# Memory keys and values of layer 0 in plain fp32, and the rows of x ahead of the small S5 quantities

### What is the reference?

```python
def rmsnorm(x, g):
    y = x * lax.rsqrt(jnp.mean(x * x, axis=-1, keepdims=True) + EPS)
    return y * g

def memory_cross_attention(h, mem, wq, wkv, wo):      # 4 heads of 64
    q = (h @ wq).reshape(b, l, 4, 64)
    k, v = jnp.split(mem @ wkv, 2, axis=-1)
    s = einsum('bhlm', q, k) * 64 ** -0.5
    return (softmax(s) @ v) @ wo

for i in range(2):                                     # x: 256 x 1024
    hn = rmsnorm(x, norm_mix[i])
    proj = hn @ w_in[i]
    ...
    x = x + merged @ w_o[i]
    x = x + memory_cross_attention(rmsnorm(x, norm_xattn[i]), rmsnorm(mem, norm_mem[i]), ...)
    x = x + peer_ffn(rmsnorm(x, norm_ffn[i]), ...)     # 8 heads, 16 of 16384 experts each
return rmsnorm(x, norm_final)
```

### What does the change do?

The scaled, transposed memory of layer 0 is kept in fp32 in `mem32`, the first 128 rows copied by ScalarE and the others by VectorE. Keys and values of layer 0 are one fp32 matmul for each product, straight from `ring`, and units 0 to 3 are not split; the ring's refill of these units waits for TensorE. VectorE makes squares and rows of x before `s5_small`; the squares' elementwise results go to two PSUM banks (`junk`) instead of `xn`. ScalarE takes the root for x before the sine of the angles. Layer 1 is unchanged.

```diff
--- before.py
+++ after.py
@@ -169,6 +169,7 @@
 
         memN = cut(arena, 0, TT, D)
         memT0 = cut(arena, 2048, KT, SEQ)
+        mem32 = cut(arena, 4096, KT, SEQ)
         qxT = cut(arena, 0, 2, SEQ)
         scx, pTx = cut(arena, 1024, TT, XH, SEQ), cut(arena, 3072, TT, XH, TT * P)
 
@@ -232,7 +233,7 @@
 
         ms_ready, root_ready = sig("ms_ready", 4, 1), sig("root_ready", 4, 1)
         xn_ready = sig("xn_ready", 8, 2)
-        xT_full, hi_made, hT_ready = sig("xT_full", 16, 4), sig("hi_made", 14, 4), sig("hT_ready", 12, 4)
+        xT_full, hi_made, hT_ready = sig("xT_full", 16, 4), sig("hi_made", 14, 2), sig("hT_ready", 12, 2)
         hT32_late = sig("hT32_late", 2)
 
         tile_done = sig("tile_done", 7)
@@ -243,7 +244,7 @@
         max_ready, exp_ready, p_ready = sig("max_ready", 2), sig("exp_ready", 2), sig("p_ready", 2)
         pT_full, pT_ready = sig("pT_full", 6), sig("pT_ready", 6)
         o_full, oT_ready = sig("o_full", 2), sig("oT_ready", 2)
-        memT_in, hm_ready, wdt_ready = sig("memT_in", 16), sig("hm_ready", 1, 1), sig("wdt_ready", 1)
+        memT_in, hm_ready, wdt_ready = sig("memT_in", 16), sig("hm_ready", 1), sig("wdt_ready", 1)
         wdt_rounded = sig("wdt_rounded", 1)
         memT_made, memT_out = sig("memT_made", 0), sig("memT_out", 0)
 
@@ -302,7 +303,7 @@
             for L in range(depth):
                 for n in range(UNITS):
 
-                    if n in WHOLE:
+                    if n in WHOLE or (L == 0 and n < U_UQKVX):
                         sp.wait_ge(unit_used.sem, unit_used.at(L, n + 1))
                     else:
                         sp.wait_ge(lo_ready.sem, lo_ready.at(L, split_no(n) + 1))
@@ -508,8 +509,24 @@
             nc.tensor.sem_inc(row_used.sem, 4)
             pe.wait_ge(const_in.sem, 16)
             transposes(lambda k: k, xT_full)
-            memory_keys()
-            memory_values()
+            for i in range(2):
+                pe.wait_ge(unit_in[i].sem, 16)
+                for kt in range(KT):
+                    if i == 0 and kt % 4 == 0:
+                        pe.wait_ge(hi_made.sem, kt // 4 + 1)
+                        pe.wait_ge(hT_ready.sem, kt // 4 + 1)
+                    m = nc.tensor.matmul(PJ[J_XK][:, i * SEQ:(i + 1) * SEQ], ring[:, i, kt * P:(kt + 1) * P],
+                                         mem32[:, kt, :], start=(kt == 0), stop=(kt == KT - 1))
+                m.then_inc(unit_used.sem, 1)
+            for tt in range(TT):
+                for kt in range(KT):
+                    if tt == 0 and kt % 4 == 0:
+                        pe.wait_ge(unit_in[2 + kt // 4].sem, 16)
+                    m = nc.tensor.matmul(PJ[J_XV][:, tt * SEQ:(tt + 1) * SEQ], mem32[:, kt, tt * P:(tt + 1) * P],
+                                         ring[:, 2 + kt // 4, (kt % 4) * SEQ:(kt % 4 + 1) * SEQ], start=(kt == 0),
+                                         stop=(kt == KT - 1))
+                    if tt == TT - 1 and kt % 4 == 3:
+                        m.then_inc(unit_used.sem, 1)
             pe.wait_ge(memT_made.sem, 4)
 
             def peer_query(L, h, half, first=False):
@@ -856,14 +873,20 @@
                 A((kxT, vx)[j], PJ[j][:, :].rearrange("p (a b) -> p a b", a=2), ACT.Copy).then_inc(proj_free[j].sem, 1)
 
             norm_root(1, 1)
-            norm_hi(lambda k: k, pr("g_mem"), b_hi)
-            for n in range(RING):
-                memory_hi(n, lambda s, k: s.at(0, k))
             for half in range(2):
-                for tt in range(TT):
-                    act.wait_ge(hT_ready.sem, 2 * half + tt + 1)
+                act.wait_ge(xT_full.sem, 2 * half + 1)
+                for k in range(4):
+                    kt = 4 * half + k
+                    i = A(mem32[:, kt, 0:P], M[half][:, k * P:(k + 1) * P], ACT.Copy, scale=pr("g_mem")[:, kt:kt + 1])
+                i.then_inc(hi_made.sem, 1)
+            nc.scalar.sem_inc(hi_ready.sem, RING)
+            for tt in range(TT):
+                for half in range(2):
+                    if tt == 1:
+                        act.wait_ge(hT_ready.sem, half + 1)
                     A(memT0[:, 4 * half:4 * half + 4, tt * P:(tt + 1) * P], M[2 * tt + half][:, :].rearrange(
                         "p (i t) -> p i t", i=4), ACT.Copy).then_inc(memT_made.sem, 1)
+            norm_root(ms_ready.at(0, 1), 1)
             s5_angles(1)
             for j in (J_XK, J_XV):
                 memory_out(j, lambda s, k: s.at(0, k))
@@ -888,7 +911,8 @@
                     src = PJ[j % 2][:, :] if len(n) == 2 else PJ[j % 2][:, :].rearrange("p (a b) -> p a b", a=n[1])
                     A(out, src, func, **kw).then_inc(proj_free[j % 2].sem, 1)
 
-                norm_root(ms_ready.at(L, 1), 1)
+                if L > 0:
+                    norm_root(ms_ready.at(L, 1), 1)
                 norm_hi(lambda k: xT_full.at(L, k), pr("g_mix"), hT32, (0,))
 
                 def turns(c):
@@ -1209,14 +1233,23 @@
             dve.wait_ge(par_in.sem, 16)
             dve.wait_ge(mem_in.sem, 16)
             norm(memN, 1)
-            norm_T(lambda k: k, pr("g_mem"), hi=b_hi, lo=b_lo)
-            dve.drain()
-            V.tensor_copy(eid[:, 3:4], layer_base).then_inc(hm_ready.sem, 1)
-            for n in range(RING):
-                memory_lo(n, lambda s, k: s.at(0, k))
-            s5_small()
+            for half in range(2):
+                dve.wait_ge(xT_full.sem, 2 * half + 2)
+                for k in range(4):
+                    kt = 4 * half + k
+                    i = TS(mem32[:, kt, P:2 * P], M[2 + half][:, k * P:(k + 1) * P], pr("g_mem")[:, kt:kt + 1], None,
+                           ALU.mult)
+                i.then_inc(hT_ready.sem, 1)
+            nc.vector.sem_inc(lo_ready.sem, RING)
             dve.wait_ge(const_in.sem, 16)
             dve.wait_ge(x_in.sem, 16)
+            for tt in range(TT):
+                V.tensor_tensor_reduce(out=junk, in0=x[:, tt, :], in1=x[:, tt, :], scale=1.0, scalar=0.0,
+                                       op0=ALU.mult, op1=ALU.add, accum_out=ssq[:, tt:tt + 1])
+                dve.drain()
+            mean_squares()
+            norm_rows(x, root_ready.at(0, 1))
+            s5_small()
 
             def routing_halves(h, tt):
 
@@ -1351,9 +1384,9 @@
                 if not more:
                     peer_added(L, 1)
 
-            norm_sums(x)
             for L in range(depth):
-                norm_rows(x, root_ready.at(L, 1))
+                if L > 0:
+                    norm_rows(x, root_ready.at(L, 1))
                 def fractions(c):
 
                     dve.wait_ge(phi_ready.sem, phi_ready.at(L, c + 1))
```

### Where does the old version spend its time?

How to read it: one execution, slowest core, us unless ns; L and a number is a source line. 1 busy time by engine, 2 the same in 40 slices (tenths; PEclk the granted TensorE clock), 3 DMA queues, 4 the chain that set the end, 5 groups by cost and what they waited for, 6 DMA issues and landing times.

```text
span 2172.8 us, 26301 instructions
## 1 busy us (share of the span) xinstructions
PE 1806.6 (83%) x7490; PEld 1095.8 (50%) x7490; DVE 1527.7 (70%) x3151; ACT 984.3 (45%) x2371; POOL 902.1 (42%) x646
## 2 busy tenths in 40 slices
PE   5999997488788788787889999874888888788886
PEld 5868996344244244332458699863343343343332
DVE  5895385676877876867758934846777777778765
ACT  5447443344444444444444464442444444444443
POOL 1016765134344444344410176832444444444462
PEclk9999999789999999999999999986999999999999
DMA  4334443199999999999933443514999999999997
GB/s 179 116 129 137 153 165 126 65 422 421 422 422 422 422 422 422 422 421 420 395 107 116 135 151 132 184 47 178 421 421 421 422 422 422 422 422 422 419 412 299
DMA packets 103429, 655.95 MB, mean 302 GB/s; under 512 B 11440, under 2 KB 11440, under 8 KB 35504
## 3 DMA queue, kind: packets, MB, share of 16 engines
q0 software_dynamic: 73728, 536.90, 59.5%
q1 hardware_dynamic: 29616, 117.98, 15.9%
HBM read 652.74 MB, written 2.10 MB: 301 GB/s over the span
## 4 chain that ended last, share of the span: by engine, by line
PE 19%; DVE 11%; DMA 11%; issue 3%; ACT 2%; DVEq 2%; POOL 2%; ACTq 0%; POOLq 0%
DMA arena<-in_table,idx 11%; PE psum L545 8%; PE psum L404 3%; DVE psum L1313 2%; PE psum L405 2%; PE psum L406 2%; POOL arena L352 1%; PE psum L403 1%; DVE arena L1504 1%; ACT gates L1064 1%; DVE xn L1117 1%; PE psum L416 1%; DVE arena L1471 0%; ACT small L1061 0%; PE psum L719 0%
## 5 line engine op out<-in xcount | busy, mean ns | idle before, releaser
L545 PE MATMUL psum<-arena,gates 128*128 128x512 f32 x2048 | 1004.1, 637 | 264.6 <-ACT gates L1064 263.9
L352 POOL DMA_INDIRECT arena<-in_table,idx x512 | 600.3, 1173 | 815.2 <-PE psum L545 602.9
L1313 DVE CUSTOM_DVE_ANT_0 psum<-arena,xn 128x1024 f32<-128x1024 f32 x512 | 631.7, 1234 | 290.1 <-DMA arena<-in_table,idx 258.0
L545 PEld LDWEIGHTS psum<-arena,gates 128*128 128x128 f32 x2048 | 387.3, 200 | 848.6 <-ACT gates L1064 485.4
L371 POOL TENSOR_TENSOR w_lo<-ring,w_hi 128x1024 fp32r<-128x1024 f32 x112 | 290.9, 2613 | 352.7 <-ACT w_hi L881 352.2
L1059 ACT ACTIVATE small<-small 128x1 f32<-128x1 f32 x512 | 102.7, 201 | 558.8 <-DVE small L1313 558.3
L404 PE MATMUL psum<-h_hi,w_hi 128*128 128x256 f32 x800 | 240.4, 300 | 3.0 <-DVE h_lo L1163 2.9
L405 PE MATMUL psum<-h_lo,w_hi 128*128 128x256 f32 x800 | 226.7, 283 | 0.0
L406 PE MATMUL psum<-h_hi,w_lo 128*128 128x256 f32 x800 | 226.6, 283 | 0.0
L1064 ACT ACTIVATE gates<-const,small 128x128 f32<-128x128 f32 x512 | 205.6, 402 | 36.4 <-issue 0.9
L881 ACT ACTIVATE w_hi<-ring 128x1024 fp32r<-128x1024 f32 x112 | 118.0, 1065 | 115.8 <-PE psum L406 93.1
(11 more groups left out here) (299 smaller groups left out, 2123.3 us busy)
## 6 DMA issues: line engine op xcount, KB each, us to landing
ring<-in_units SPq DMA_DIRECT2D x176, 512.0 KB, 3.5
zs<-in_wq SPq DMA_DIRECT2D x16, 1024.0 KB, 8.9
arena<-in_table,idx POOLq DMA_INDIRECT x512, 12.8
par<-in_par SPq DMA_DIRECT2D x2, 799.0 KB, 6.4
arena<-in_mem SPq DMA_DIRECT2D x1, 1024.0 KB, 6.5
x<-in_x SPq DMA_DIRECT2D x1, 1024.0 KB, 8.6
memT_scratch<-arena SPq DMA_DIRECT2D x1, 1024.0 KB, 5.0
uT<-in_g_ffn SPq DMA_DIRECT2D x2, 512.0 KB, 6.0
```

The costliest lines, as they stand in the source:

```text
L352: pool.indirect_dma_start(out=rows[:, k % SLOTS, :], out_offset=None, in_=table_d, in_offset=bass.IndirectOffsetOnAxis(ap=idx[:, tt, k:k + ...
L545: m = nc.tensor.matmul(M[2 * tt + half][:, :], diag[:, k % 4, :], rows[:, k % SLOTS, D + half * HALF:D + (half + 1) * HALF], start=(first ...
L1313: V.tensor_tensor_reduce(out=junk, in0=rows[:, s, 0:D], in1=xn[:, tt, :], scale=1.0, scalar=0.0, op0=ALU.mult, op1=ALU.add, accum_out=act_ ...
```

### How fast was the old version?

| what | value |
|---|---|
| time, median of 3 | 2175.98 us (2174.82 to 2177.22) |
| profiled execution | 2174.57 us, its span 2172.8 us |
| granted clock, mean | 0.935 |
| TensorE busy | 1806.6 us, 83% |
| VectorE busy | 1527.7 us, 70% |
| TensorE idle ahead of the first memory product | 4.4 us, for w_lo (L1191) |
| TensorE idle ahead of the transposes of x | 3.6 us, for xn (L1136) |
| granted clock 12:20, 20:23, 23:31 us | 0.97, 0.51, 1.00 |

### What did the forecast say?

It took a VectorE and TensorE chain to bound the start until about 40 us: 9.2 us earlier at layer 0's first matmul, 2 us more behind, less the unseen, gave 10.5 us gain: 2165.5 us, range 2162.5 to 2169.5 us.

### Faster or slower?

New time over old: 0.9957, so close to no change.

The kernel with the change takes 2167.13 us (median of 6 runs, 2165.3 to 2169.09); before takes 2176.6 us in the same runs (2174.82 to 2177.91). The ratio is 0.9957, interval 0.9947 to 0.9968: 9.5 us less. The profiled execution took 2167.82 us.

The account below looks back on a forecast made before the run.

Parts of the forecast that it names:

- a chain of VectorE and TensorE: Until about 40 us, ahead of layer 0: only these two engines set the time, and everything later follows from data.
- 9.2 us at the first projection: Layer 0's first matmul: it moves from 40.04 to about 30.8 us once the splits are gone.
- 2 us behind it: After layer 0's first matmul: half clock costs about 1.6 us, but GpSimd's 2.0 us wait and the slow stretch vanish.
- 0.7 us for what it could not see: Deduction from the summed gains, worded only as "less what I can't see", leaving a gain of 10.5 us.
- 32 matmuls of 221 ns: TensorE's memory products ahead of layer 0: plain matmuls taking 7.1 us, from 15.6 to about 23 us.
- 4 us of slack: TensorE ahead of layer 0: transposes of x done about 26.5 us, then some 4 us idle until about 30.8 us.
- a block of 8.1 us: VectorE's small S5 quantities, after the rows of x: from 21.5 to 29.6 us, before four scaled copies.
- a new idle of TensorE of some 4 us: Ahead of layer 0's first matmuls: they may then run at half clock, costing about 1.6 us.
- the 2.0 us wait for GpSimd's tiles gone: TensorE behind layer 0's first matmuls: the 2.0 us wait vanishes.
- the slow stretch behind: 16 matmuls after the wait for GpSimd's tiles: the slowness vanishes, where they took 5.31 instead of 3.5 us.
- The strongest way to slower: Clock stays low through 128 plain matmuls up to 74 us: costs 28 us, about 2193 us; slower had chance 0.02.

### Why was the prediction right, and which step of it missed?

**The main cause.** The 9.5 us (2176.6 to 2167.13 us) come from taking the splits of memory and of four weight units out of the stretch ahead of layer 0. With plain fp32 memory products and the small S5 quantities back at their old place, ahead of the rows of x, the kernel took 2166.46 us against 2175.18 us (ratio 0.9959, 0.9948 to 0.9969), like the whole change with 0.9957 (0.9947 to 0.9968). With the splits kept and only the order of VectorE's and ScalarE's work changed it took 2173.03 us, ratio 0.9992 (0.9982 to 1.0003); its trace shows some 3 us won, but beside plain fp32 the order adds nothing. The kernel with the old place kept one small part of the new order, ScalarE's root for x ahead of the sine, worth some 0.5 us there by an estimate from its rows. In the traces the 80 rows that follow the S5 inputs start at 46.70 us instead of 56.40 us, 9.7 us earlier, and the first gather at 416 us still has 9.5 us of it.

**Where the 9.7 us are.** These are times from start to start in the two traces. TensorE starts memory at 15.41 instead of 19.95 us, since it no longer waits for VectorE to split weights: 4.54 us won. Memory itself takes 14.72 us instead of 13.06 us: 1.66 us lost. The idle of 3.60 us before the transposes of x is gone. The transposes take 1.91 us at the full clock instead of 3.43 us at half: 1.52 us won. A wait of 0.43 us is new. That is 4.54 - 1.66 + 3.60 + 1.52 - 0.43 = 7.57 us at the first projection. TensorE's wait for GpSimd's tiles shrinks from 2.05 to 1.53 us (0.5 us), which brings the 8.0 us at the tiles. Behind them 16 rows take 3.62 us instead of 5.31 us at a clock that was partly half: 9.7 us in all.

**The direction: right. The size: near, in part by luck.** The prediction said that the stretch ahead of layer 0 is a chain of VectorE and TensorE that everything later follows, and gave a gain of 10.5 us, 2165.5 us; the gain was 9.5 us and the time 2167.13 us. The 10.5 us were 9.2 us at the first projection, 2 us behind it, less 0.7 us for what it could not see. Measured were 7.6 us at the projection and 2.1 us behind it. That the 0.7 us went the right way is luck.

**The step that missed: what a plain fp32 product costs.** The prediction took the memory products as 32 matmuls of 221 ns, 7.1 us, done at about 23 us, and so gave TensorE 4 us of slack ahead of layer 0. They take 14.7 us and end at 30.1 us. A row of the projection said x32, and that was read as 32 products; it is 2 tiles of 8 products, 16 in all, and each product is two rows of the trace. From start to start a row takes 216 ns (32 of them from 23.22 to 30.13 us), so a product of 128x256 takes 432 ns. Three fp32r matmuls take 3 x 120 = 360 ns at the same clock. Plain fp32 is thus the dearer form on TensorE, and it wins here only because it needs no split. The Trainium skill, "FP8 and Floating Point Precision", section "TensorE Precision Notes", gives true fp32 four passes through the array; 432 ns against 120 ns for one reduced-precision matmul is 3.6 times, which is near it.

**A second miss: the small S5 quantities.** The prediction moved them as a block of 8.1 us. At their new place they took 9.7 us, 21.5 to 31.2 us, because GpSimd's memset of 1.80 us starts on the same signal, the rows of x: an operation on 128x16 elements beside it took 1.82 instead of 0.17 us. With the memset moved to 12.6 us (and half of the products of the memory values left out) it took 0.17 us, and the later marks stood 1.7 us earlier. The Trainium skill, "SBUF — State Buffer", section "Who interferes with whom", says that VectorE in its two-port modes and GpSimd contend for one pair of ports, and that whoever issues first holds it for the whole instruction while the other blocks; the 1.82 us beside a memset of 1.80 us agrees.

**Why the two misses together cost 1.6 us at the projection.** The prediction had TensorE through the transposes of x at 26.5 us, VectorE through the small quantities at 29.6 us and the first projection at 30.8 us; measured were 32.0, 31.1 and 32.47 us. The two chains now meet. With the small quantities back ahead of the rows of x, VectorE had nothing to do for 1.81 us but wait for the transposes, and began its first copy 1.08 us after they began; in the change that moment is 31.21 us, and VectorE came from the small quantities at 31.20 us. With half of the values' products left out, TensorE was through 4.3 us earlier and then idle for 4.51 us, and the projection still started at 32.23 us, 0.2 us earlier like the first transposes of that run. So either miss alone would have cost nearly the same 1.6 us, an estimate from these rows. That their sizes met is chance.

**Behind the projection: 2 us as predicted, by another way.** The prediction expected a new idle of TensorE of some 4 us and half clock behind it (1.6 us lost), the 2.0 us wait for GpSimd's tiles gone, and with it the slow stretch behind (1.8 us). In fact the idle is 0.43 us, and the clock was granted 1.00 behind it: the 32 rows took 7.14 against 7.07 us, nothing lost. The wait for GpSimd stayed, 0.5 us shorter, and the slow stretch did go (1.7 us). The two errors cancel. The wait stays because the tiles don't hang on TensorE: they follow VectorE's last copy and the small operations behind it, which begin at 33.28 instead of 41.28 us. So with half of the values' products left out the half clock did come (8.83 instead of 7.14 us for the 32 rows), and the shorter wait for GpSimd swallowed it.

**The other side.** The strongest way to slower was that after the new idle the clock would stay low through 128 rows of matmuls. It did not happen: it was granted 1.00 in all stretches read between 31 and 56 us. The long idle that this needed was missing too. Where half of the values' products were left out there was one, of 4.51 us; the clock was 0.50 from 34 to 36 us and 1.00 again from 38 us.

### What carries over to other kernels?

Splitting an operand also costs the engines that split: where TensorE waits for the splits, a form that is 20% dearer on TensorE (432 against 360 ns) can still be the faster one, as here. Count products from the source, not from the count of a row, before a duration is multiplied: a plain fp32 product was two rows here. When work moves in an engine's order, look at what other engines start on the same signal.

### What did the runs show of the hardware that was not expected?

- A plain fp32 product of 128x256 is two rows, each 221 ns long and 216 ns from start to start, while an fp32 transpose of 128x128 is one row: 16 of them in 1.91 us at the full clock, 3.59 us at half (38 to 40 us of the kernel before, granted 0.50).
- A memset of GpSimd of 1.80 us held a VectorE operation on 128x16 elements for 1.82 us, in the change and in the kernel that kept the splits and changed only the order; the same operation took 0.17 us with the memset elsewhere. Scaled copies out of PSUM were not lengthened beside it: in the kernel before, four of them started 0.48 us before the memset of 37.27 to 39.07 us ended and took 1.13 us, as the next four did without it.
- Idles of TensorE of 2.05 us (the kernel before) and of 1.95 us (half of the values' products left out, memset early) were followed by half clock; ones of 1.53 us (the change) and 1.54 us (plain fp32 with the old place of the small quantities) were not.
- The granted clock of the profile reads 1.00 from the start of the kernel, yet the 16 transposes of memory took 3.65 us in every trace, as long as those of x at 0.50 (3.59 us). The first plain fp32 rows behind them may have been slow for the same reason: the 32 rows of the keys took 7.30 to 8.34 us in the four traces that have them, those of the values 7.07 us in the two that have all 32. That is likely, and not shown.
- The lower clock also comes where no longer idle stands ahead of it: in the kernel with plain fp32 and the old place of the small quantities the profiled execution was granted 0.61 from 75 to 80 us and 0.50 from 80 to 85 us, where the change had 1.00 with the same idle of 0.95 us, and lost 4.5 us there. That execution took 2169.93 us, the median of ten is 2166.46 us. So single traces are compared here up to 60 us, and the first gather of the change (9.5 us earlier) is one trace against one.
